# Rope in two attention layers: turned keys beside the keys, and a permutation of partitions on VectorE, in place of rotation products on TensorE

### Which function is being tuned?

```python
MLA_HEADS, MLA_NOPE, MLA_ROPE, MLA_V = 16, 128, 64, 128
SWA_Q_HEADS, SWA_KV_HEADS, SWA_HEAD_DIM, SWA_ROPE_DIM = 32, 4, 64, 16

def rope(x, positions, rot_dim):
    half = rot_dim // 2
    inv_freq = ROPE_THETA ** (-jnp.arange(0, rot_dim, 2, dtype=jnp.float32) / rot_dim)
    ang = positions.astype(jnp.float32)[..., None] * inv_freq
    cos = jnp.cos(ang)[:, :, None, :]
    sin = jnp.sin(ang)[:, :, None, :]
    xf = x.astype(jnp.float32)
    x1, x2, rest = xf[..., :half], xf[..., half:rot_dim], xf[..., rot_dim:]
    out = jnp.concatenate([x1 * cos - x2 * sin, x2 * cos + x1 * sin, rest], axis=-1)
    return out.astype(x.dtype)
...
# layer one, per head: q is 128 plain + 64 rotated dims; one rotated key of 64 dims serves all heads
q_rope = rope(q[..., MLA_NOPE:], positions, MLA_ROPE)
k_rope = rope(k_rope[:, :, None, :], positions, MLA_ROPE)[:, :, 0, :]
s = einsum(q_nope, k_nope) + einsum(q_rope, k_rope)     # then causal softmax, times v
...
# layer two: the first 16 of a head's 64 dims are rotated, 8 query heads share a key head
q = rope(q.reshape(B, S, SWA_Q_HEADS, SWA_HEAD_DIM), positions, SWA_ROPE_DIM)
k = rope(k.reshape(B, S, SWA_KV_HEADS, SWA_HEAD_DIM), positions, SWA_ROPE_DIM)
```

### What was edited?

In layer one the rotation is moved to the key side. A score is q.cos.k + q.sin.(turned k): the queries' raw rope rows are copied twice, one copy multiplied by cos and the other by sin, on 128 partitions, and the key tile holds the rotated key in its upper 64 rows and the rotated key turned by a quarter (halves exchanged, one negated) in its lower 64 rows. The key tile is made once on VectorE from PSUM. One product over 128 partitions then replaces the product with the zero-padded key tile, and the rotation products are gone. ScalarE makes four copies of 64x256 per step instead of two.

In layer two the exchange of 8 partitions with their neighbours is done by VectorE's stream_shuffle, with the sign kept in the sine table. The rotation products of queries and keys are gone, and ScalarE places the keys straight from the rotated tile, without the four doubling products.

```diff
+SWAPPED = list(range(8, 16)) + list(range(8)) + list(range(16, 32))
...
-                c[m, C_INV + col] = inv[(m % 64) % (rot // 2)]
+                c[m, C_INV + col] = inv[(m % 64) % (rot // 2)] * (-1.0 if col and m % 64 < rot // 2 else 1.0)
...
@@ TensorE
             first_gate(0)
-            pe.wait_ge(kr_raw, 1)
             pe.wait_ge(consts_in, 16)
-            f32mm(banks[5][:, 0:SEQ], cst[:, C_RMLA:C_RMLA + P], qraw[:, :]).then_inc(kr_rot, 1)
             first_gate(1)
...
                             f32mm(to, qn[:, h, q * P:(q + 1) * P], kn[:, h, 0:nk], q == 0, False)
-                            f32mm(to, qr[:, q * P:(q + 1) * P], krz[:, h, 0:nk], False, False)
+                            f32mm(to, q_two[:, h, q * P:(q + 1) * P], k_two[:, 0:nk], False, False)
...
                     after(pe, ml["q_out"], i + 1)
-                    f32mm(banks[1][:, SEQ:2 * SEQ], cst[:, C_RMLA:C_RMLA + P], qraw[:, :]).then_inc(ml["rot"], 1)
...
-            def keys_rotated():
-
-                after(pe, sw["kv_out"], 1)
-                f32mm(banks[6], cst[:, C_RSWA:C_RSWA + P], kraw[:, :, :]).then_inc(sw["k_rot"], 1)
-
-            def keys_twice():
-
-                after(pe, sw["k_rope"], 1)
-                for g in range(SWA_KV):
-                    last = f32mm(banks[4 + g // 2][:, (g % 2) * SEQ:(g % 2 + 1) * SEQ],
-                                 cst[:, C_DUP + (g % 2) * P:C_DUP + (g % 2 + 1) * P], krot[:, g // 2, :])
-                last.then_inc(sw["k_dup"], 1)
...
-                def rotate(k):
-
-                    if project:
-                        after(pe, sw["q_out"], i + 1)
-                        f32mm(banks[k], cst[:, C_RSWA:C_RSWA + P],
-                              qsr[:, 2 * k:2 * k + 2, :]).then_inc(sw["rot"], 1)
...
-                    tiles(8, 9)
-                    rotate(0)
-                    rotate(1)
-                    tiles(10)
+                    tiles(8, 9, 10)
...
@@ ScalarE
-            act.wait_ge(tiles_used, T_KR + 2)
-            nc.scalar.copy(qraw[0:64, :], banks[4][0:64, 0:SEQ])
-            nc.scalar.copy(qraw[64:P, :], banks[4][0:64, 0:SEQ]).then_inc(kr_raw, 1)
...
-                    for to, frm in ((qraw[0:64, :], banks[0][0:64, SEQ:2 * SEQ]), (qraw[64:P, :], banks[1][64:P, 0:SEQ]),
+                    for to, frm in ((q_twice[0:64, 0, :], banks[0][0:64, SEQ:2 * SEQ]),
+                                    (q_twice[64:P, 0, :], banks[0][0:64, SEQ:2 * SEQ]),
+                                    (q_twice[0:64, 1, :], banks[1][64:P, 0:SEQ]),
+                                    (q_twice[64:P, 1, :], banks[1][64:P, 0:SEQ]),
                                     (qn[:, 0, :], banks[0][:, 0:SEQ]), (qn[0:64, 1, :], banks[0][64:P, SEQ:2 * SEQ]),
                                     (qn[64:P, 1, :], banks[1][0:64, 0:SEQ])):
...
-                after(act, sw["k_dup"], 1)
+                after(act, sw["k_rope"], 1)
...
-                        last = nc.scalar.copy(kz[half, g, h, :], banks[4 + g // 2][half, (g % 2) * SEQ:(g % 2 + 1) * SEQ])
+                        last = nc.scalar.copy(kz[half, g, h, :], krot[64 * (g % 2):64 * (g % 2) + 64, g // 2, :])
...
@@ VectorE
-            dve.wait_ge(kr_raw, 1)
-            v.tensor_tensor(qr[:, :], qraw[:, :], cosm[:, :], ALU.mult)
-            dve.wait_ge(kr_rot, 1)
-            done(v.tensor_tensor(rtmp[:, :], banks[5][:, 0:SEQ], sinm[:, :], ALU.mult))
-            done(v.memset(krz[:, :, :], 0.0))
-            for h in range(2):
-                half = slice(64 * h, 64 * h + 64)
-                last = v.tensor_tensor(krz[half, h, :], qr[half, :], rtmp[half, :], ALU.add)
-            last.then_inc(kr_done, 1)
+            dve.wait_ge(tiles_used, T_KR + 2)
+            dve.wait_ge(trig_done, 1)
+            kr = banks[4][:, 0:SEQ]
+            v.tensor_tensor(k_two[0:64, :], kr[0:64, :], cosm[0:64, :], ALU.mult)
+            v.scalar_tensor_tensor(k_sin[0:32, :], kr[32:64, :], -1.0, sinm[32:64, :], ALU.mult, ALU.mult)
+            done(v.tensor_tensor(k_sin[32:64, :], kr[0:32, :], sinm[0:32, :], ALU.mult))
+            done(v.tensor_tensor(k_two[0:64, :], k_two[0:64, :], k_sin[0:64, :], ALU.add))
+            v.tensor_copy(k_two[64:96, :], k_two[32:64, :])
+            v.tensor_scalar(k_two[96:P, :], k_two[0:32, :], -1.0, None, ALU.mult)
+            v.tensor_copy(cosm[64:P, :], sinm[64:P, :]).then_inc(kr_done, 1)
...
-                    v.tensor_tensor(qr[:, :], qraw[:, :], cosm[:, :], ALU.mult)
-                    after(dve, ml["rot"], i + 1)
-                    done(v.tensor_tensor(rtmp[:, :], banks[1][:, SEQ:2 * SEQ], sinm[:, :], ALU.mult))
-                    v.tensor_tensor(qr[:, :], qr[:, :], rtmp[:, :], ALU.add).then_inc(ml["q_rope"], 1)
+                    v.tensor_tensor(q_two[:, :, :], q_twice[:, :, :], over(cosm, 2), ALU.mult).then_inc(ml["q_rope"], 1)
...
                 done(v.tensor_tensor(krot[:, :, :], kraw[:, :, :], over(coss, 2), ALU.mult))
-                after(dve, sw["k_rot"], 1)
-                done(v.tensor_tensor(stmp[:, :, :], banks[6].rearrange("p (h n) -> p h n", h=2), over(sins, 2), ALU.mult))
-                v.tensor_tensor(krot[:, :, :], krot[:, :, :], stmp[:, :, :], ALU.add).then_inc(sw["k_rope"], 1)
+                v.memset(carry[:, :], 0.0)
+                done(v.stream_shuffle(k_swapped[:, :, :], kraw[:, :, :], SWAPPED))
+                done(v.tensor_tensor(k_swapped[:, :, :], k_swapped[:, :, :], over(sins, 2), ALU.mult))
+                v.tensor_tensor(krot[:, :, :], krot[:, :, :], k_swapped[:, :, :], ALU.add).then_inc(sw["k_rope"], 1)
...
-                        after(dve, sw["rot"], 2 * i + (k + 1))
                         if k == 0:
+                            after(dve, sw["q_out"], i + 1)
                             after(dve, sw["q_placed"], i)
-                            done(v.tensor_tensor(qs_next[:, :, :], qsr[:, :, :], over(coss, 4), ALU.mult))
-                        done(v.tensor_tensor(stmp[:, :, :], banks[k].rearrange("p (h n) -> p h n", h=2), over(sins, 2), ALU.mult))
-                        two = qs_next[:, 2 * k:2 * k + 2, :]
-                        last = v.tensor_tensor(two, two, stmp[:, :, :], ALU.add)
-                        if k:
-                            last.then_inc(sw["q_rope"], 1)
+                            v.memset(carry[:, :], 0.0)
+                            done(v.stream_shuffle(qs_next[:, :, :], qsr[:, :, :], SWAPPED))
+                            done(v.tensor_tensor(qs_next[:, :, :], qs_next[:, :, :], over(sins, 4), ALU.mult))
                         else:
-                            done(last)
+                            done(v.tensor_tensor(qsr[:, :, :], qsr[:, :, :], over(coss, 4), ALU.mult))
+                            v.tensor_tensor(qs_next[:, :, :], qs_next[:, :, :], qsr[:, :, :], ALU.add).then_inc(sw["q_rope"], 1)
```

More of the change, by code:

```diff
@@ L229, in program @@
         qs_next = sb("q_swa_next", [P, 4, SEQ], F32, a0)
-        krz = sb("k_rope_placed", [P, 2, SEQ], F32, a0)
+        k_two = sb("k_rope_and_turned", [P, SEQ], F32, a0)
         a0.close()
@@ L252, in program @@
         sd = sb("sink_distance", [P, 2, 2], F32, att)
+        carry = small[:, 62:63]
         rc = sb("row_rcp", [P, 2, 2], F32, att)
@@ L256, in program @@
         cosm = sb("cos_mla", [P, SEQ], F32, a1)
-        sinm = sb("sin_mla", [P, SEQ], F32, a1)
         coss = sb("cos_swa", [P, SEQ], F32, a1)
@@ L270, in program @@
         qn = sb("q_nope", [P, 2, SEQ], F32, a2)
-        qr = sb("q_rope", [P, SEQ], F32, a2)
+        q_two = sb("q_cos_and_sin", [P, 2, SEQ], F32, a2)
         kn = sb("k_nope", [P, 2, SEQ], F32, a2)
         vm = sb("v_mla", [P, TT, 2 * MLA_V], F32, a2)
-        qraw = sb("rope_in", [P, SEQ], F32, a2)
-        rtmp = sb("rope_tmp", [P, SEQ], F32, a2)
+        q_twice = sb("q_rope_twice", [P, 2, SEQ], F32, a2)
+        k_sin, sinm = q_twice[:, 0, :], q_twice[:, 1, :]
         a2.close()
@@ L284, in program @@
         qs = sb("q_swa", [P, 4, SEQ], F32, a3)
-        stmp = kraw
+        k_swapped, stmp = qs[:, 0:2, :], kraw
         a3.close()
@@ L379, in program @@
         c_tr, c_hh, c_hl = sem("c_tr"), sem("c_hh"), sem("c_hl")
-        kr_raw, kr_rot, kr_done = sem("kr_raw"), sem("kr_rot"), sem("kr_done")
+        kr_done = sem("kr_done")
         dve_chain, act_chain, pool_chain = sem("dve_chain"), sem("act_chain"), sem("pool_chain")
@@ L387, in program @@
                 "y32_done", "y_split")
-        ml = names("mla", *pair, "q_out", "k_out", "v_out", "rot", "q_rope", "tanh", "gate")
-        sw = names("swa", *pair, "q_out", "q_placed", "rot", "q_rope", "tanh", "gate", "vz", "sink_exp",
-                   "graw", "kv_out", "k_rot", "k_rope", "k_dup", "kz0", "kz1")
+        ml = names("mla", *pair, "q_out", "k_out", "v_out", "q_rope", "tanh", "gate")
+        sw = names("swa", *pair, "q_out", "q_placed", "q_rope", "tanh", "gate", "vz", "sink_exp",
+                   "graw", "kv_out", "k_rope", "kz0", "kz1")
```

(9 more changed lines are left out.)

### Where does the old version spend its time?

The page is one execution under the profiler, slowest core; times in us unless marked ns, Lnnn a source line. Parts: engine busy times, 40 slices in busy tenths (PEclk is TensorE's granted clock), DMA queues, the critical chain, the costliest instruction groups (busy, mean ns, idle before and its releaser), DMA issues. The chain is left out here.

```text
span 1881.2 us, 35235 instructions
## 1 busy us (share of the span) xinstructions
PE 1832.6 (97%) x13160; PEld 1697.6 (90%) x13160; DVE 1141.9 (61%) x1645; ACT 889.1 (47%) x1336; POOL 148.5 (8%) x180
## 2 busy tenths in 40 slices
PE   6999999999999999999999998999999999999998
PEld 5899998899898778999999788999999999988886
DVE  6555655655665666766556555666666666754445
ACT  6454454445445455454343444555454445433333
POOL 1001101000101100000000000100000000023331
PEclk9999999999999999999999998999999999999999
DMA  7545455565444455655555464665666665666664
GB/s 227 166 140 158 145 156 164 183 182 164 143 137 144 135 179 170 180 180 155 148 155 158 155 193 130 202 191 180 193 197 200 196 194 178 193 204 194 192 192 141
DMA packets 234939, 324.33 MB, mean 172 GB/s; under 512 B 12288, under 2 KB 170260, under 8 KB 234224
## 3 DMA queue, kind: packets, MB, share of 16 engines
q1 hardware_dynamic: 233440, 318.61, 55.3%
q0 software_dynamic: 1136, 4.58, 0.8%
q10 hardware_dynamic: 288, 0.11, 0.0%
HBM read 321.14 MB, written 2.11 MB: 172 GB/s over the span
## 5 line engine op out<-in xcount | busy, mean ns | idle before, releaser
L1701 DVE TENSOR_TENSOR w_low<-raw,w_high 128x1024 fp32r<-128x1024 f32 x603 | 736.7, 1230 | 635.8 <-ACT w_high L1206 634.0
L1206 ACT CAST w_high<-raw 128x1024 fp32r<-128x1024 f32 x603 | 628.1, 1050 | 688.3 <-PE bank L507 360.5
L505 PE MATMUL bank<-hT_high,w_high 128*128 128x256 f32 x2640 | 740.6, 281 | 8.3 <-DVE hT_low L1718 2.8
L507 PE MATMUL bank<-hT_high,w_low 128*128 128x256 f32 x2640 | 733.3, 278 | 0.0
L506 PE MATMUL bank<-hT_low,w_high 128*128 128x256 f32 x2640 | 733.3, 278 | 0.0
L505 PEld LDWEIGHTS bank<-hT_high,w_high 128*128 128x128 f32 x2640 | 498.3, 189 | 13.3 <-issue 3.4
L506 PEld LDWEIGHTS bank<-hT_low,w_high 128*128 128x128 f32 x2640 | 497.7, 189 | 1.3 <-issue 1.2
L507 PEld LDWEIGHTS bank<-hT_high,w_low 128*128 128x128 f32 x2640 | 497.8, 189 | 0.0
L513 PE MATMUL bank<-w_high,yT_high 128*128 128x512 f32 x384 | 152.2, 396 | 3.3 <-POOL yT_low L2496 1.8
L514 PE MATMUL bank<-w_low,yT_high 128*128 128x512 f32 x384 | 150.5, 392 | 0.0
L515 PE MATMUL bank<-w_high,yT_low 128*128 128x512 f32 x384 | 150.4, 392 | 0.0
(11 more groups left out here) (320 smaller groups left out, 2119.5 us busy)
## 6 DMA issues: line engine op xcount, KB each, us to landing
raw<-in_w_up SPq DMA_DIRECT2D x176, 512.0 KB, 4.5
raw<-in_w_in SPq DMA_DIRECT2D x88, 512.0 KB, 3.7
raw<-in_w_down SPq DMA_DIRECT2D x88, 512.0 KB, 4.4
raw<-in_w_swa SPq DMA_DIRECT2D x72, 512.0 KB, 3.7
raw<-in_w_c SPq DMA_DIRECT2D x50, 512.0 KB, 3.8
raw<-in_w_mlao SPq DMA_DIRECT2D x32, 512.0 KB, 3.7
raw<-in_w_swao SPq DMA_DIRECT2D x32, 512.0 KB, 3.7
raw<-in_w_out SPq DMA_DIRECT2D x32, 512.0 KB, 3.6
```

What stands on the lines that cost most here:

```text
L505: nc.tensor.matmul(to, h, act_h[:, chunk, :], start=first, stop=False, skip_group_check=True)
L507: return nc.tensor.matmul(to, l, act_h[:, chunk, :], start=False, stop=last, skip_group_check=True)
L1206: nc.scalar.copy(whi(tile, i, n), raw[s][:, :]).then_inc(high_made, 1)
L1701: v.tensor_tensor(wlo(tile, i, n), raw[s][:, :], whi(tile, i, n).bitcast(F32), ALU.subtract).then_inc(low_made, 1)
```

### What were the times without the change?

| what | value |
|---|---|
| time, median of three runs | 1879.05 us |
| the profiled execution's own time | 1883.02 us |
| its span | 1881.2 us |
| TensorE busy (PE) | 1832.6 us, 97% |
| VectorE busy (DVE) | 1141.9 us, 61% |
| ScalarE busy (ACT) | 889.1 us, 47% |
| GpSimd busy (POOL) | 148.5 us, 8% |
| HBM traffic | 172 GB/s over the span, queue q1 55.3% of the 16 DMA engines |
| granted TensorE clock, mean | 0.994 |
| layer-one steps, 120 to 145 us of the span | PE 25.00, DVE 15.02, ACT 12.64 us of 25 |
| layer-two steps, 500 to 560 us | PE 58.46, DVE 38.53, ACT 28.20 us of 60 |
| layer-two steps, 440 to 500 us | PE 59.33, DVE 38.45, ACT 27.18 us of 60 |
| one 128x1024 float32 product or sum on VectorE | 1218 ns |
| the same, 128x512, and 128x256 | 691 ns, and 425 ns |
| a 64x256 float32 copy from PSUM on ScalarE | 367 ns |
| PE's wait for the first gate of layer one | 3.8 us, once |

### What happened to the run time?

Change in run time: -0.35%.

The changed kernel took 1872.71 us, the median of nine runs (1872.21 to 1876.62), against 1879.2 us for the kernel before beside it; the ratio is 0.9965, with a 95% interval of 0.9956 to 0.9973. That is 6.5 us faster, about half of the 13.7 us that were forecast, and 0.7 us outside the range. The profiled execution took 1872.36 us with a span of 1870.5 us; its first wait, ahead of anything changed, happened to be 1.1 us shorter than in the profile of before (12.2 against 13.3 us). The two profiled executions lie 10.7 us apart because the one of before (1883.02 us) was 3.8 us above its kernel's median: behind layer two, between 1150 and 1170 us, it had granted clocks of 0.77 and 0.88, where the changed kernel had 1.00.

The account below looks back on a forecast made before the run. TensorE was taken to bound the kernel, with work added on other engines hidden. Savings of 0.7 + 6.9 + 1.7 + 0.9 + 4 + 0.7 = 14.9 us, less about 1 us, led to 1865.5 us, range 1861 to 1872.

Parts of the forecast that it names:

- whatever leaves TensorE's stream in layer two leaves the span: Layer-two steps: TensorE, busy 58.5 to 59.3 of 60 us, bounds the kernel, so work removed from it shortens the time.
- The direction: Whole kernel: faster by over 0.2%, chance 0.94; within 0.2%, 0.04; slower, 0.02.
- The turned keys of layer one: Layer one, TensorE: first key rotation 0.7 us, eight query rotations 4 us, wait for turned queries 0.7 us saved.
- The wait of 1.0 us before the first scores: Layer one: TensorE's one wait for the turned queries mostly goes, counted as 0.7 us saved.
- the 1 us taken off: Layer one, first gate at 86 to 89 us: TensorE idles 3.8 us, so about 1 us saved before it may be lost.
- the eight rotations: Layer one: eight query rotations leave TensorE, some 0.45 to 0.7 us each, say 4 us.
- The products for the keys of layer two and the rotations of its first step: Layer two, TensorE: doubling of keys 1.7 us, key rotation 0.9 us, first pair of query rotations 1.7 us saved.
- The costs of the added operations: VectorE and ScalarE: shuffle about 1.22 us, layer-one product about 0.7 us, ScalarE copies 0.37 us each, all hidden.
- four pairs: 6.9 us: Layer two: four pairs of query rotations leave TensorE, 1.7 us each, saving 6.9 us.
- the 0.9 us of new VectorE work per step: Layer two: VectorE's four operations of about 1.22 us replace 1.22 + 4 x 0.69 us; the extra 0.9 us hides.
- The rival that was named: Layer two: slow shuffle delays weight halves and queries; TensorE stalls some 5 us in each of four steps, 1886 us; slower 0.02.

### Why was the prediction half right?

**The main cause of the shortfall.** The prediction held that whatever leaves TensorE's stream in layer two leaves the span, because TensorE was busy 58.5 to 59.3 of 60 us there. In the three repeated steps of layer two, which both project and attend, it did not: the step was 60.01 us long and is 59.91. TensorE already waited 1.05 us a step for the normalised probabilities of the fourth pair of heads, at the end of a chain through VectorE and ScalarE. The change shortened TensorE's part ahead of that chain and lengthened VectorE's, so the wait became 2.07 us, another of 0.26 us appeared before the third pair's value products, and the saving was spent. The plainest evidence: with two products that nothing reads put back in each step where the rotations had stood, some 6.9 us of TensorE's stream, the kernel took 1872.22 us, no more than the 1872.71 us without them. They did cost 1.8 us in the first step; in the repeated steps, of 60.1 us with them, the wait fell to 1.05 us in exchange, and the falls of TensorE's clock told of below went. And with the same work in another order (second half of the rope moved into an idle stretch of VectorE, ScalarE's copy of the queries moved behind the weight tiles) the wait was 0.2 us, the step 58.09 us and the time 1864.76 us. With the shuffle, sine product and sum of the layer-two queries left out the time was 1865.19 us, the wait 1.04 us.

**What was right.** The direction, and the price of the products where TensorE does not wait for an attention chain. The turned keys of layer one were put at about 5.4 us, less 1 us that might be lost at a wait; with layer one's part alone the kernel ran 6.4 us faster (1873.11 against 1879.46), with an interval of about 4.3 to 8.6 us. In the traces of before and after, the copy of the layer-two keys starts at 405.66 and 399.26 us, 6.4 us earlier, of which 1.1 us lie in the first wait: 5.3 us. Two terms in it were off and cancelled, by luck. The wait of 1.0 us before the first scores was to give 0.7 us and gave 0.15, since ScalarE's copy of the keys then held the scores up. And the 1 us taken off was not lost: the wait for the first gate stayed 3.8 us, but it ended at 87.34 instead of 89.71 us, 1.3 us earlier beyond the 1.1 of the first wait. From there to the copy of the keys it was 315.95 us and is 311.92: 4.0 us, as put for the eight rotations. The products for the keys of layer two and the rotations of its first step, which attends to nothing, were put at 1.7 + 0.9 + 1.7 = 4.3 us. The first layer-two scores started at 449.8 us with layer one's part alone and at 443.3 with both, 6.5 us earlier, of which 1.9 lay ahead of the copy of the keys (401.2 and 399.3): 4.6 us. The costs of the added operations were right too: 1.305 us for the shuffle, where 1.22 had been put, and 0.68 us for the product in layer one, where 0.7 had been put.

**The step that failed.** The term "four pairs: 6.9 us" counted three repeated steps at 1.7 us each, 5.2 us in all, and the 0.9 us of new VectorE work per step was taken to hide because VectorE was busy 60% of the time. From the first scores to the transposes of the first repeated step it was 55.9 us before and is 55.9 after; the second step brought 0.1 us. The overlap was taken for granted. A busy share of 60% did not say that VectorE was free at that place: in the second step its rope ended at 550.08 us, some 1.4 us after the weight half behind it could have been taken (ScalarE had it ready at 548.61), and the maxima stood behind both.

**What the sum did not have.** The longer waits cost clock besides. After two of the three waits of 2.05 to 2.07 us TensorE ran at half rate for some 3 us. The step with the first fall took 61.28 us against 59.81 before, and from the last wait to layer two's last gated output it was 57.08 us against 55.54: 1.5 us each, 3.0 us in the profiled run. The other runs did not escape: the two stretches of 10 us with the falls, at 0.85 and 0.83, lower the mean clock over 1870 us by 0.0017, and that mean was 0.991 to 0.995 in all nine timed runs of the changed kernel, but 0.996 or 0.997 in all seven with layer one's part alone and 0.996 in seven of eight with the products put back. The lead over the kernel before was 11.0 us at the first layer-two scores (443.3 against 454.3) and 8.1 us at layer two's last gated output (677.5 against 685.6). In sum: 5.3 us for layer one, 4.6 for the keys and the first step, 0.1 in the repeated steps, less 3.0 lost to the clock, make 7.0 us, which is the lead of 8.1 us without the 1.1 us of the first wait; between the medians it is 6.5.

**The rival that was named.** It had the weight halves and queries come late through a shuffle of several times 1.22 us. The shuffle was not slow (1.305 us), but lateness on VectorE was the right family of causes, and the order of the work sufficed for it. ScalarE's copy of the queries, 1.05 us, stood in the same chain already before the change. With that copy alone moved the wait was 1.10 us and the time 1868.32 us (1865.24 us in the run with the highest clock, 0.996, and 1870.12 us in the two with the lowest, 0.993); with the rope's second half alone moved the wait was 1.6 to 1.8 us and the time 1870.6 us; with both, 1864.76 us.

**What stays open.** Why the clock fell after the second and third of three equal waits and not after the first was not separated. The variants with waits of 1.05 us or less at that place had no fall in layer two, nor had the profiled run of the one with 1.6 to 1.8 us; the one with 1.10 us had one, after another wait of 1.44 us. In the timed runs only the mean clock is known, and not where it fell. It also falls elsewhere: of 14 runs of the kernel before, nine had 0.996 or 0.997 and took 1877.5 to 1880.6 us, and five had 0.994 and took 1881.9 to 1882.7 us.

### What carries over to other kernels?

When an engine is nearly always busy but still shows a short wait in every step of a loop, ask what chain ends there before pricing work taken off that engine: work removed ahead of the wait is given back to it. Read the other engines by their order at that point, not by their busy share, and when work is moved to them, place it in a stretch in which they wait for something else; here the place was worth 8 us between the medians (1872.71 and 1864.76), or some 6.6 us by the two ratios to the kernel before (0.9965 and 0.993), at least as much as the whole change had brought. Small waits can also cost a second time through the clock, here about 3 us.

### What was not expected of the hardware?

Waits of about 2 us on TensorE were followed by half-rate matmuls (0.21 us apart instead of 0.12) for about 3 us in two cases of three, at 1.5 us each. A VectorE shuffle within 32 partitions, 128x1024 float32, took 1.305 us against 1.225 us for a product of that size. Copies of 64x256 from PSUM on ScalarE took 0.37 us (32 of them, 362 to 378 ns), as much as those of 128x256, also where they led from one half of the partitions to the other.
